# Decay rows in four buffers, mixer norms behind the output projection, operands made during the input projection

## The diff under test

The decay exponents' row part no longer comes from TensorE. The cumulative sums are also made as rows (`acs_rows`), stored to DRAM and read back as a broadcast to all partitions, straight into `dec`, which now has four buffers and is processed in pairs. The sums themselves are made after unit 7 and not after unit 10, and the scalar chain ahead of them moves from VectorE's steps 8 and 9 to steps 3 to 6.

The two norms of the mixer are no longer applied to the operands. The gMLP half is projected into banks 2, 0, 1, 3 and the SSD half into banks 4 to 7. The sum of squares of the gMLP half is the diagonal of Gram products of `u`. The results are scaled by the reciprocal roots per row: the gMLP half by ScalarE, the SSD half by VectorE in `residual`. The operands `mgh` and `mgl` are made from the `u` that is not normalised, in steps 17 to 19 and behind them. The 24 `keep_busy` matmuls ahead of the output projection go. The transposes of `y` move from behind output unit 1 to behind unit 2.

```diff
# TensorE
-                def segments(i):
-                    pe.wait_ge(decin_done, 8 * layer + i + 1)
...
-                    pe.matmul(B[2][:], ones[:], dec_in[:, i % 2].rearrange("p e q -> p (e q)"), start=True, stop=True, skip_group_check=True).then_inc(seg_ps, 1)
+                def gram_sums():
+                    pe.wait_ge(y_done, 4 * (layer + 1))
+                    for t in range(NT):
+                        for h in range(GH):
+                            ins = pe.matmul(B[7][:, t * P:t * P + P], u[:, h, t * P:t * P + P], u[:, h, t * P:t * P + P], start=(h == 0), stop=(h == GH - 1), skip_group_check=True)
+                    ins.then_inc(gram_ps, 1)
...
-                    if i == 10:
+                    if i == 7:
                         pe.wait_ge(dA_done, layer + 1)
...
+                        for c in range(NT):
+                            ins = pe.matmul(B[2][0:HEADS, (1 + c) * P:(2 + c) * P], dtt[:, 2, c * HEADS:(c + 1) * HEADS], upper[:], start=True, stop=True, skip_group_check=True)
+                        ins.then_inc(acs_ps, 1)
...
-                    if i >= 12:
-                        segments(i - 12)
-                    if i >= 13:
+                    if i in (13, 15, 17, 19):
                         within(i - 13)
+                        within(i - 12)
...
-                square_sums(0)
...
-                pe.wait_ge(y_done, 4 * (layer + 1))
-                keep_busy(2, 24)
...
+                    if i == 4:
+                        pe.wait_ge(msl_done, layer + 1)
-                    deep(first_wout[layer] + i, 0, sh, sl, KK * (i % 4), NT, i == 0, i == WOUT - 1)
-                    if i == 1:
-                        pe.wait_ge(yn_done, layer + 1)
+                    deep(first_wout[layer] + i, 0, sh, sl, KK * (i % 4), NT, i % 4 == 0, i % 4 == 3, GBANK if i < 4 else (4, 5, 6, 7), i == WOUT - 1, bank_free if i == 0 else None)
+                    if i == 2:
+                        gram_sums()
+                        pe.wait_ge(yz_done, layer + 1)
                         for b in range(4):
+                            if b == 3:
+                                pe.wait_ge(gram_done, layer + 1)
...
-                    if i == 3:
-                        pe.wait_ge(msl_done, layer + 1)
+                    if i == 5:
+                        pe.wait_ge(part_done, layer + 1)
                         broadcast_gate(2 * layer)
# ScalarE
+                def load_decays(i):
+                    c, g = divmod(i, GROUPS)
+                    act.dma_start(dec[:, i % 4].rearrange("p e q -> p (e q)"),
+                                  acs_dram[layer, c, HPG * g:HPG * (g + 1)].rearrange("e q -> (e q)").partition_broadcast(P)).then_inc(dec_landed[i % 4], 16)
...
+                    if i in (13, 15):
+                        act.wait_ge(yd_ps, 8 * layer + i - 11)
+                        load_decays(i - 9)
+                        load_decays(i - 8)
+                    if i in (11, 13, 15, 17):
+                        act.wait_ge(seg_done, 8 * layer + i - 9)
+                        b = (i - 11) % 4
+                        act.activation(dec[:, b:b + 2], dec[:, b:b + 2], ACT.Exp).then_inc(decay_done, 1)
+                    if i == 8:
+                        act.wait_ge(acs_done, layer + 1)
+                        act.dma_start(acs_dram[layer].rearrange("c h q -> h c q"), acs_rows[:]).then_inc(acs_stored, 16)
                     if i == 10:
+                        act.wait_ge(wsT_done, layer + 1)
+                        act.wait_ge(acs_stored, 16 * (layer + 1))
+                        for n in range(4):
+                            load_decays(n)
...
-                        square(i - 17)
-                square(3)
...
+                        gated_high(i - 17)
                 hi(first_wout[layer] + 1)
+                gated_high(3)
                 for i in range(2, WOUT):
                     hi(first_wout[layer] + i)
                     if i == 3:
+                        act.wait_ge(yz_done, layer + 1)
+                        for t in range(NT):
+                            o.step(act.activation(z[:, t], y[:, t], ACT.Square, accum_out=ss[:, 4 + t:5 + t]))
...
                     if i == 5:
+                        act.wait_ge(rg_done, layer + 1)
+                        act.wait_ge(gemm_done, first_wout[layer] + 4)
+                        for q in range(4):
+                            ins = act.activation(y[:, q // 2, q % 2 * 512:q % 2 * 512 + 512], B[GBANK[q]][:], ACT.Copy, scale=gs[:, q // 2:q // 2 + 1])
+                        ins.then_inc(part_done, 1)
+                    if i == 7:
                         gb_evac(2 * layer)
# VectorE
                 for i in range(WIN):
+                    if i in (11, 13, 15, 17):
+                        segment(i - 11)
+                        segment(i - 10)
...
+                    if i in (18, 19):
+                        gated_low(2 * (i - 18))
+                        gated_low(2 * (i - 18) + 1)
-                    if i in (15, 17, 19):
+                    if i in (14, 16, 18):
                         gather_y(i - 14)
+                        gather_y(i - 13)
+                lo(first_wout[layer] + 1)
+                for h in range(4, GH):
+                    gated_low(h)
                 gather_y(6)
                 gather_y(7)
-                dve.wait_ge(grms_done, layer + 1)
-                link(dve.reciprocal(rroot[:], B[0][:, 0:SEQ]))
...
+                lo(first_wout[layer] + 2)
...
-                dve.wait_ge(yms_done, layer + 1)
-                link(dve.reciprocal(ss[:, 6:8], ss[:, 6:8]))
...
+                dve.wait_ge(part_done, layer + 1)
+                dve.wait_ge(gb_done, 2 * layer + 1)
+                for t in range(NT):
+                    link(dve.tensor_tensor(y[:, t], y[:, t], gbc[:], ALU.mult))
+                    step(dve.tensor_tensor(x[:, t], x[:, t], y[:, t], ALU.add))
                 residual(2 * layer, lambda q: B[4 + q][:], scratch, first_wout[layer] + WOUT)
```

More of the change, by code:

```diff
@@ L61 @@
 JOBS = 16
+GBANK = (2, 0, 1, 3)
 HALF = P // 2
@@ L143, in hybrid_trunk @@
         xdec, _ = place("xdec", [P, D], at=at_xbc + D * 4)
[L144 to L147, removed]
+        mgh, _ = place("mgh", [P, KD, SEQ], F32R, at=at_xbc + KD * SEQ * 4)
+        mgl_t, _ = place("mgl", [P, 2, KD // 2, SEQ], F32R, at=at_v)
+        mgl = [mgl_t[:, k % 2, k // 2] for k in range(KD)]
+        msh, _ = place("msh", [P, KD, SEQ], F32R, at=at_hTh)
+        msl, _ = place("msl", [P, KD, SEQ], F32R, at=at_hTl)
         hT, _ = place("hT", [P, KD, SEQ], at=at_xbc)
@@ L216, in hybrid_trunk @@
         landed = [sem(f"landed{s}") for s in range(RING)]
+        dec_landed = [sem(f"dec_landed{s}") for s in range(4)]
         ada_landed = [sem(f"ada_landed{s}") for s in range(2)]
@@ L459, in _ @@
                     c, g = divmod(i, GROUPS)
[L460 to L463, removed]
+                    pool.wait_ge(decay_done, 4 * layer + i // 2 + 1)
+                    pool.tensor_tensor(dec[:, i % 4], dec[:, i % 4], cbm[:, c, g].unsqueeze(1).broadcast_to([P, HPG, P]), ALU.mult).then_inc(wdec_done, 1)
             pool.wait_ge(x_done, 3)
@@ L533, in _, with gated_high @@
                 norm += 1
-                def square(b):
+                def gated_high(b):
                     act.wait_ge(yo_ps, layer + 1)
                     act.wait_ge(gate_done, 4 * layer + b + 1)
-                    act.activation(usq[:, 2 * b:2 * b + 2], u[:, 2 * b:2 * b + 2], ACT.Square).then_inc(gsq_done, 1)
+                    for h in (2 * b, 2 * b + 1):
+                        act.activation(mgh[:, h], u[:, h], ACT.Copy, scale=pcol[:, layer, ONW + h:ONW + h + 1]).then_inc(mgh_done, 1)
+                def load_decays(i):
+                    c, g = divmod(i, GROUPS)
+                    act.dma_start(dec[:, i % 4].rearrange("p e q -> p (e q)"),
+                                  acs_dram[layer, c, HPG * g:HPG * (g + 1)].rearrange("e q -> (e q)").partition_broadcast(P)).then_inc(dec_landed[i % 4], 16)
                 for i in range(WIN):
@@ L598, in _ @@
                     if i >= 17:
-                        square(i - 17)
-                square(3)
[L602 to L606, removed]
-                hi(first_wout[layer] + 1)
[L608 to L612, removed]
+                        gated_high(i - 17)
+                hi(first_wout[layer] + 1)
+                gated_high(3)
                 for i in range(2, WOUT):
@@ L778, in turned, with deep @@
                 ins.then_inc(gemm_done, 1)
-            def deep(n, turn, xh, xl, k0, nt, start, last):
+            def deep(n, turn, xh, xl, k0, nt, start, last, banks=(4, 5, 6, 7), by_tile=None, ready=None):
                 unit(n, turn)
                 h, l = whl(n, KK)
-                by_tile = last and nt == NT
+                by_tile = last and nt == NT if by_tile is None else by_tile
                 for o in range(NT * KK if by_tile else KK):
@@ L789, in deep @@
```

(77 more changed lines are left out.)

73 lines of the change are left out of this document (23 added, 50 removed).

## What the kernel has to compute

```python
proj = h @ w_in[i]
z, xs, bm, cm, dt_raw, u, v = jnp.split(proj, splits, axis=-1)
...
# SSD head group, chunks of 128 rows
dt = jax.nn.softplus(dt_raw + dt_bias)
a_cs = jnp.cumsum(dt * a, axis=2)
seg = a_cs[:, :, :, None] - a_cs[:, :, None]
decay = jnp.exp(jnp.where(causal, seg, -jnp.inf))
y_diag = jnp.einsum("bcqsg,bcqsge,bcsgep->bcqgep", cb, decay, xdt)
...
y_ssd = rms_norm(y * jax.nn.silu(z)) * norm_w
# gMLP head group
sv = jnp.einsum("hts,bcshd->bcthd", ws_m, v) + bs.T[None, None, :, :, None]
y_gmlp = rms_norm((u * sv).reshape(b, l, D_GMLP)) * out_norm_w
...
mix = jnp.concatenate([y_ssd, y_gmlp], axis=-1) @ w_out[i]
x = x + (1.0 + g1) * mix
```

## Baseline

| | before |
|---|---|
| median of 3 runs | 1518.79 us (1516.43 to 1519.87) |
| profiled execution, its time | 1515.29 us |
| its span | 1513.4 us |
| TensorE matmul busy | 1391.6 us (92%) |
| VectorE busy | 1245.7 us (82%) |
| ScalarE busy | 954.6 us (63%) |
| GpSimd busy | 72.6 us (5%) |
| mean granted TensorE clock | 0.975 |

### Its profile

The page is one execution under the profiler, slowest core; times in us unless marked ns, Lnnn a source line. Parts: engine busy times, 40 slices in busy tenths (PEclk is TensorE's granted clock), DMA queues, the critical chain, the costliest instruction groups (busy, mean ns, idle before and its releaser), DMA issues.

```text
span 1513.4 us, 21570 instructions
## 1 busy us (share of the span) xinstructions
PE 1391.6 (92%) x7859; PEld 1181.3 (78%) x7865; DVE 1245.7 (82%) x1392; ACT 954.6 (63%) x949; POOL 72.6 (5%) x63
## 2 busy tenths in 40 slices
PE   1998999999998998999899999999999999999994
PEld 0997878799996997867778777887778877788773
DVE  6697588877776787685798999989999899998996
ACT  3475654533433676654466877668777687867883
POOL 0004210000000022201000000000000000000000
PEclk9998999999999999999999999999999999999997
DMA  9657324687883736322498999989999899999991
GB/s 369 242 216 280 109 108 152 251 322 294 310 308 129 279 123 257 113 96 83 165 349 342 373 372 419 342 336 379 372 412 347 336 380 372 408 340 349 378 410 69
DMA packets 69300, 427.30 MB, mean 282 GB/s; under 512 B 9312, under 2 KB 11744, under 8 KB 23008
## 3 DMA queue, kind: packets, MB, share of 16 engines
q1 hardware_dynamic: 69216, 426.12, 72.9%
HBM read 425.05 MB, written 1.05 MB: 282 GB/s over the span
## 4 chain that ended last, share of the span: by engine, by line
PE 61%; DVE 22%; issue 8%; ACT 6%; DMA 2%; POOL 0%; SPq 0%; DVEq 0%; ACTq 0%
PE bank L748 17%; PE bank L749 16%; PE bank L750 16%; DVE wl L1584 9%; DVE wl L1159 3%; ACT wh L679 3%; PE bank L1039 2%; ACT wh L494 2%; PE bank L1064 2%; DVE adaw L1168 2%; PE bank L1065 2%; PE bank L1087 1%; DMA raw<-in_win_units 1%; DVE mixed L1578 1%; DMA raw<-in_ada_first 1%
## 5 line engine op out<-in xcount | busy, mean ns | idle before, releaser
L1584 DVE TENSOR_TENSOR wl<-raw,wh 128x2048 fp32r<-128x2048 f32 x261 | 592.4, 2287 | 51.6 <-ACT wh L679 50.4
L679 ACT ACTIVATE wh<-raw 128x2048 fp32r<-128x2048 f32 x261 | 494.5, 1912 | 65.4 <-PE bank L750 64.8
L1159 DVE TENSOR_TENSOR wl<-raw,wh 128x2048 fp32r<-128x2048 f32 x92 | 212.2, 2307 | 99.0 <-ACT wh L494 98.4
L494 ACT ACTIVATE wh<-raw 128x2048 fp32r<-128x2048 f32 x92 | 175.8, 1913 | 126.3 <-PE bank L750 94.3
L748 PE MATMUL bank<-wh,hTh 128*128 128x256 f32 x608 | 176.2, 290 | 2.0 <-DVE hTl L1187 2.0
L749 PE MATMUL bank<-wl,hTh 128*128 128x256 f32 x608 | 173.4, 285 | 0.0
L750 PE MATMUL bank<-wh,hTl 128*128 128x256 f32 x608 | 173.0, 285 | 0.0
L1064 PE MATMUL bank<-wh,jobs 128*128 128x512 f32 x352 | 144.8, 411 | 9.1 <-DVE wl L1584 7.6
L748 PE MATMUL bank<-wh,jobh 128*128 128x512 f32 x352 | 143.2, 407 | 10.7 <-issue 5.7
L749 PE MATMUL bank<-wl,jobh 128*128 128x512 f32 x352 | 138.8, 394 | 0.0
L750 PE MATMUL bank<-wh,jobl 128*128 128x512 f32 x352 | 138.7, 394 | 0.0
(11 more groups left out here) (301 smaller groups left out, 2526.6 us busy)
## 6 DMA issues: line engine op xcount, KB each, us to landing
raw<-in_moe_units SPq DMA_DIRECT2D x264, 1024.0 KB, 7.0
raw<-in_win_units SPq DMA_DIRECT2D x40, 1024.0 KB, 7.8
adaw<-in_ada_w SPq DMA_DIRECT2D x80, 512.0 KB, 4.4
raw<-in_dense_units SPq DMA_DIRECT2D x33, 1024.0 KB, 9.1
raw<-in_wout_units SPq DMA_DIRECT2D x16, 1024.0 KB, 4.8
raw<-in_ada_first SPq DMA_DIRECT2D x8, 1024.0 KB, 14.2
x<-in_x SPq DMA_DIRECT2D x2, 512.0 KB, 9.5
wsraw<-in_gmlp_ws SPq DMA_DIRECT2D x2, 512.0 KB, 9.0
```

The lines of the kernel that those rows point to most:

```text
L494: act.activation(pair_of(n)[0], raw[:, slot(n)], ACT.Copy).then_inc(hi_done, 1)
L679: act.activation(pair_of(n)[0], raw[:, slot(n)], ACT.Copy).then_inc(hi_done, 1)
L1159: dve.tensor_tensor(l, raw[:, slot(n)], h.bitcast(F32), ALU.subtract).then_inc(split_done, 1)
L1584: dve.tensor_tensor(l, raw[:, slot(n)], h.bitcast(F32), ALU.subtract).then_inc(split_done, 1)
```

## Forecast, written ahead of the run

TensorE was taken to set the pace through most of the input projections, losing it at the handover to VectorE and ScalarE finishing the gMLP norm. Per layer 14 + 5 + 3 - 9 = 13, 26 us for two: 1493 us, range 1480 to 1507.

## On the chip

The kernel now needs 1.6% less time.

| | before | after |
|---|---|---|
| median | 1517.61 us (4 runs, 1514.61 to 1519.87) | 1494.15 us (4 runs, 1491.55 to 1497.49) |
| ratio to before, 95% interval | | 0.984 (0.9822 to 0.9858) |
| profiled execution: time, span | 1515.29, 1513.4 us | 1493.19, 1491.2 us |
| TensorE / VectorE / ScalarE / GpSimd busy, us | 1391.6 / 1245.7 / 954.6 / 72.6 | 1369.6 / 1237.2 / 929.4 / 50.3 |
| mean granted TensorE clock | 0.975 | 0.976 |

The forecast was 1493 us. The kernel is 23.5 us faster.

A forecast was written before the change was run, and what follows sets the result against it.

The forecast's parts named there:

- The handover falls by about 14 us per layer: Between input and output projection: with the norm out of the operands, unit 0 could start near 205, about 14 us less per layer.
- Inside the input projection 8 us per layer: Eight decay matmuls leave TensorE, 6.9 us per layer, counted as 5; ending the 3.7 us wait for cumulative sums counted as 3.
- The Gram products cost about 2 us: In the output projection: work that comes back on TensorE, about 2 us per layer.
- Stalls of 1 to 2 us ahead of output units 1 and 2: Output projection: unit 1's split runs after the gate of the last heads, 1 to 2 us, and as much before unit 2.
- About 3 us ahead of unit 4: Output projection: transposes move behind unit 2, so one 5.5 us unit must hide evacuations, low parts, diagonals and unit 4's split.
- One to three us for scaling and adding the first half: Output projection: VectorE scales and adds the first half, four passes of about 1.15 us, in part behind unit 7.
- some 9 in each and more in layer 0: Work coming back in the output projection: together some 9 us per layer, more in layer 0, where modulation work shares VectorE.
- The channel mixers are untouched: Stages outside the two changed projections: no change in time counted for the channel mixers.
- The route to a slower kernel: VectorE waits for broadcast decay rows, stalls halve the clock: about 15 us per layer lost, near 1523 us; slower 0.06.

## Review

### Why the forecast of 1493 us was met, and which of its steps were not

**The main cause.** The change has two parts, and the kernel is faster mainly by the first. The decay part alone (decay rows by DMA instead of eight TensorE matmuls per layer, sums made earlier) brought the kernel from 1517.3 to 1497.8 us. That is 19.5 of the 23.5 us. In the trace most of it lies in two places: the last eight units of the input projection became 7.0 and 6.6 us shorter, and the way from there to the output projection 4.8 us shorter in each layer. The norm part brought the rest, 3.7 us, which is within the noise of the two ratios. It too did what it was made for: it let the output projection start 9.7 us sooner in each layer. But nearly all of that was paid back. In the traces it cost 10.3 us in the two output projections and 2.4 us on the way to the two mixers behind them, and the expert stage, whose code it doesn't touch, took 5.4 us more, while the input projections differed by 2.5 us in its favour: 19.4 - 10.3 - 2.4 - 5.4 + 2.5 = 3.8 us. With TensorE made to wait for the operands again, and nothing else undone, the kernel took 1517.8 us. So the norm part is worth its while only by that overlap: without it, it would eat up the gain of the decay part.

**Step by step.**

- *The handover falls by about 14 us per layer.* It fell from 16.9 to 2.4 us, 14.5. The size was right, the reason in part wrong: I put all of it down to the norm leaving the operands. With the decay part alone the handover was already 12.1 us, 4.8 less: VectorE had two groups of `y` left to gather and not four, and the 24 filler matmuls ahead of the output projection ran at a granted clock of 1.00 and not 0.75. In the kernel before these fillers also ended 2.9 us after the first normalised operands were there.
- *Inside the input projection 8 us per layer: 5 of the 6.9 us of eight decay matmuls, and 3 of a wait of 3.7 us for the cumulative sums.* The traces show 9.0 and 8.9. From the start of unit 12 to the end it is 5.5 and 5.9 us. Seven decay matmuls stand there, 6.0 us, and not eight: the eighth stands in the handover, where its time was counted already. With eight dummy matmuls put back per layer, the same stretch and the handovers grew by only 6.5 us of the 13.8 that the dummies themselves take (7.9 against the mean of four kernels with the same projection). So the matmuls alone are worth 3 to 4 us per layer and not the 5 that I kept, and the stretch is shorter for other reasons too. One is a wait of TensorE for GpSimd's products, 1.5 and 1.6 us in the two layers, which is gone; the rest is open. The 3.7 us for the sums are gone as well, but the sums now stand behind unit 7: units 5 to 7 took 5.9 us more in layer 0, against 8.1 us less at units 10 and 11.
- *The Gram products cost about 2 us.* They cost 3.6. I priced 16 products from a group that the timeline shows as eight matmuls in 1.1 us. Those are four products: the trace writes two records for each float32 product here, and 32 records for the Gram products.
- *Stalls of 1 to 2 us ahead of output units 1 and 2, as their splits stand behind the gate.* There was none ahead of unit 1 and 0.26 us ahead of unit 2. In the changed order VectorE has finished the gate of the last heads at 198.6 us, and the split of unit 1 at 201.6, in time.
- *About 3 us ahead of unit 4, as the transposes stand one unit later and leave less time for its split.* The wait was 2.6 us in layer 0 and 1.4 in layer 1. With the gate's diagonals made after the split of unit 4, it was 0.8 and 0.5: it was VectorE's order, as forecast. In layer 0 the granted clock fell behind the wait (0.58 in four microseconds), and units 4 and 5 together took 12.7 us, where layer 1 took 11.1. That fall doesn't follow from the wait alone: the changed kernel kept 1.00 behind 2.56 us of it in two variants, with TensorE made to wait for the operands and with 64 small instructions put at the head of its program.
- *One to three us for scaling and adding the first half.* 2.5 us in layer 0, where four VectorE passes of 1.2 us stand behind a load of modulation weights, and 0.3 us in layer 1, which has no such load and has them done before the last unit ends. The costs summed to 10.8 us in layer 0 and 5.9 in layer 1, where some 9 in each and more in layer 0 were forecast.
- *The channel mixers are untouched.* This step failed. The dense mixer was the same to 0.1 us. The expert stage, with not a line changed, took 780.8 us in place of 773.5. At each of the two jumps back of its loop TensorE idled on instruction issue a second time, and the granted clock was at the lower level around it. With 64 small instructions put at the head of TensorE's program, where TensorE was idle anyway, the second idle times went and the stage took 774.4 us (the median 1489.1 us). The sum of the steps ahead of that stage, 29.6 us in the trace, was thus more than the 26 forecast, and 7.4 us of it was lost behind them.

So the forecast hit by luck in part: a gain that was too small and a loss that was not foreseen nearly cancelled. The route to a slower kernel, VectorE waiting for the broadcast rows, did not open: the rows took 7.3 us to land (median), and none of VectorE's waits is for them.

**What stays open.** Which place of the loop is a bad one, and whether the place alone decides. The kernel before with small instructions put ahead, so that by the count of matmuls and weight loads its loop stands where the changed kernel's does, got an expert stage longer by 2.7 us and not by 7, and no second idle time. It is also open what else shortened the last eight units of the input projection, and what the 24 filler matmuls cost by themselves.

### What to carry to other kernels

Time two joined ideas apart: here one carried 19.5 us, and the other won 19 us at one place and paid 13 back in the stages right behind it. A gain at a handover is worth what remains after the work moved behind it; list each item that the next stage now has less time to hide. Count a group's records against its products before using it as a price. When work is put back to price it, look whether the time rose where the work stands: here half of a rise that matched the sum lay elsewhere.

### What the runs showed of the hardware

At the jump back of the expert loop TensorE idled 2.8 to 3.9 us on issue in every one of the eight profiled kernels, and in three of them a second time, 1.3 to 2.5 us. Those three moved 61 packets on an instruction queue, the other five 59 or 60. With 64 small instructions more ahead of the loop the changed kernel lost its second idle times, so in these two traces the time of the loop depended on how much code stood ahead of it. The Trainium skill, in "Runtime: NRT & Kernel Launch", section on instruction fetch mechanics, says that instructions are refilled in blocks of 256, and that a taken branch to a target outside of the fetched window waits for a DMA of that block. The idle times at the jump agree with it. That the second idle time is a block that comes late is a guess; the profile names no releaser for it.

The granted clock did not follow the length of an idle time alone. At the second jump of the changed kernel, where TensorE idled 2.90 us up to 1107.29 and 1.71 us up to 1111.86, the windows were (start and end, length, busy us and count of PE, PEld, DVE, ACT, POOL, then granted clock, DMA share, GB/s):

```profile
1106.00:1107.00 1.00, 0.00 (x0) 0.00 (x0) 0.28 (x1) 1.00 (x2) 0.00 (x0) 1.00 0.98 410
1107.00:1108.00 1.00, 0.71 (x3) 0.63 (x4) 1.00 (x1) 1.00 (x3) 0.00 (x0) 0.95 1.04 434
1108.00:1109.00 1.00, 1.00 (x4) 0.80 (x3) 1.00 (x2) 1.00 (x1) 0.00 (x0) 0.50 0.96 401
...
1111.00:1112.00 1.00, 0.14 (x1) 0.13 (x1) 1.00 (x1) 0.00 (x0) 0.00 (x0) 0.50 0.90 344
1112.00:1113.00 1.00, 1.00 (x3) 0.81 (x3) 0.70 (x1) 0.00 (x0) 0.00 (x0) 0.50 1.09 434
1113.00:1114.00 1.00, 1.00 (x4) 0.60 (x4) 0.00 (x0) 0.00 (x0) 0.00 (x0) 0.50 0.81 188
1114.00:1116.00 2.00, 2.00 (x10) 1.72 (x9) 0.00 (x0) 1.81 (x1) 0.00 (x0) 0.82 0.75 307
```

The clock fell less than a microsecond after the first idle time, so the second did not cause the fall, though it lies within it. The kernel before idled 2.86 us at the same place and kept 1.00. Nor does the fall need a second idle time: with the decay part alone, which has none, the granted clock was 0.66 and 0.50 in the five microseconds behind the two jumps. Behind the 2.57 us at output unit 4 in layer 0 the changed kernel fell to 0.50 too, while two variants of it with 2.56 us there kept 1.00. What tells these cases apart the runs don't show. Layer 1's input projection took 148.5 us at a mean granted clock of 0.99 and 153.1 us at 0.96 in two kernels whose code is the same there.
